# Square-root tables loaded earlier, four copies and one scaling moved, and one set of loads spread over three steps of a trunk kernel

## What was changed

At its start and after the last unit of each feed-forward, ScalarE takes a square root of a constant into an unused column. In the first norm, x tiles 6 and 7 are copied from the transposes by ScalarE instead of VectorE, and the sums of squares of token tiles 0 and 1 are taken earlier in ScalarE's stream. In `pw1` the split of weight chunk 2 stands ahead of the root and the reciprocal, and the preparation of the convolution's constants stands behind the first scaling. In the attention the keys, biases and values of the second pair of heads are issued in steps 0, 1 and 2 instead of all in step -1, and the last value rows of sample 1 in step 1 instead of ahead of step -1.

```diff
--- before.py
+++ after.py
@@ -746,15 +746,17 @@
         sp.wait_ge(S["pe_chunk"], CB["wo"])
         sp.wait_ge(S["evac"], MB["q"] + 12 + 4)
         sp.dma_start(sbias[:], sbd).then_inc(S["sbias_in"], 16)
-        value_rows(1, 2)
         for s in range(-1, UNITS + 3):
             after = sample_keys_of(s)
             if after and after[0] + 1 < NB:
                 sp.wait_ge(S["t_mm"], TURN["ks", *after, PAIRS - 1][0] + 1)
                 key_rows(after[0] + 1, after[1])
-            if s == -1:
+            if s == 0:
                 pair_keys(1)
+            elif s == 1:
                 pair_bias(1)
+                value_rows(1, 2)
+            elif s == 2:
                 pair_values(1)
             kp = prompt_keys_of(s)
             if kp and kp[1] == 2 and kp[0] + 1 < PAIRS:
@@ -1042,6 +1044,10 @@
             act.wait_ge(S[f"f_in{slot}"], count)
             o, a = out_parts(n, g, m, 0)
             nc.scalar.copy(o, a).then_inc(S["f_h"], 1)
+
+        def root_table():
+
+            nc.scalar.activation(rstdT[:, 7:8], eps[:, 0:1], ACT.Sqrt)
 
         def units_start(n, g, kinds=None):
             for what in kinds or KINDS[g]:
@@ -1087,6 +1093,8 @@
             silu(NU - 1)
             out_high(n, g, 1)
             act_high(NU - 1)
+            if g == 1:
+                root_table()
 
         def outputs(n, g):
 
@@ -1144,6 +1152,8 @@
             act.wait_ge(S["x_t"], k + 1)
             nc.scalar.copy(tokens(xT, k)[:, 0:SEQ], ps[:, X_BANK[k], :]).then_inc(S["xa_copied"], 1)
 
+        act.wait_ge(S["consts_ready"], 1)
+        root_table()
         x_tile(0)
         x_tile(1)
         act.wait_ge(S["gain_ready"], 1)
@@ -1151,13 +1161,15 @@
         x_tile(2)
         x_tile(3)
         splits_high(0)
+        x_tile(6)
+        x_tile(7)
         units_start(0, 0, ("A1",))
         terms_high(1)
+        token_sums(0, 1)
         units_start(0, 0, ("SA",))
         splits_high(1)
         units_start(0, 0, ("A2", "SB"))
         terms_high(2)
-        token_sums(0, 1)
         splits_high(2)
         terms_high(3)
         token_sums(2, 3)
@@ -1166,6 +1178,7 @@
         feed_forward(0)
 
         act.wait_ge(S["par_ready"], 1)
+        split_high(CB["pw1"] + 2, 2, SIZE["pw1"])
         std("pw1")
         def conv_out(n):
 
@@ -1177,6 +1190,8 @@
         for ct in range(KD):
             for v in range(2):
                 c = CB["pw1"] + 2 * ct + v + 2
+                if c == CB["pw1"] + 2:
+                    continue
                 split_high(c, c % 4, NEXT_SIZE["pw1"] if ct == KD - 1 else SIZE["pw1"])
             act.wait_ge(S["evac"], MB["pw1"] + 2 * ct + 6)
             nc.scalar.activation(tb[:], tb[:], ACT.Sigmoid, bias=column(ct, B_PW1 + 1)).then_inc(S["glu_done"], 1)
@@ -1627,8 +1642,8 @@
         def sample_part(g):
 
             dve.wait_ge(S["xs_t"], g + 1)
-            if g < 2:
-                dve.wait_ge(S["xa_copied"], 2 * g + 2)
+            if g != 2:
+                dve.wait_ge(S["xa_copied"], 6 if g == 3 else 2 * g + 2)
             o = xT[:, 2 * g:2 * g + 2].rearrange("p k a b -> p k (a b)")[:, :, SEQ:TOK]
             nc.vector.tensor_copy(o, ps[:, XS_BANK[g], 0:2 * SMP].rearrange("p (k n) -> p k n", k=2)
                                   ).then_inc(S["x_ready"], 2)
@@ -1652,7 +1667,7 @@
         sample_part(1)
         x_tiles(2)
         splits_low(0)
-        x_tiles(3)
+        sample_part(3)
         units_start(0, 0, ("A1",))
         units_sums(0, 0)
         sums_of(1)
@@ -1668,14 +1683,18 @@
         feed_forward(0)
 
 
+        split_low(CB["pw1"] + 2, 2, SIZE["pw1"])
         invert_std("pw1")
-        nc.vector.memset(ucat[:, :, 0:30], 0.0)
-        nc.vector.memset(ucat[:, :, UE:UW], 0.0)
-        nc.vector.memset(wR[:, NQ - 1, :, NS - 1:NS], 0.0)
-        for q in range(NQ):
-            n = len(range(q, CW, NQ))
-            nc.vector.tensor_copy(wR[:, q, :, 0:n], par[:, :, W_DW + q:NPAR:NQ])
-        nc.vector.reduce_sum(id32[:], ident[:].rearrange("p (q i) -> p i q", q=NQ), AX.X).then_inc(S["wr_ready"], 1)
+
+        def prepare():
+            nc.vector.memset(ucat[:, :, 0:30], 0.0)
+            nc.vector.memset(ucat[:, :, UE:UW], 0.0)
+            nc.vector.memset(wR[:, NQ - 1, :, NS - 1:NS], 0.0)
+            for q in range(NQ):
+                n = len(range(q, CW, NQ))
+                nc.vector.tensor_copy(wR[:, q, :, 0:n], par[:, :, W_DW + q:NPAR:NQ])
+            nc.vector.reduce_sum(id32[:], ident[:].rearrange("p (q i) -> p i q", q=NQ), AX.X).then_inc(S["wr_ready"], 1)
+
         us = ucat[:, :, 30 + SEQ:UE].rearrange("p k (b t) -> p k b t", b=NB)
 
         def state(half):
@@ -1715,11 +1734,14 @@
             size = NEXT_SIZE["pw1"] if ct == KD - 1 else SIZE["pw1"]
             for v in range(2):
                 c = CB["pw1"] + 2 * ct + v
-                split_low(c + 2, (c + 2) % 4, size)
+                if c > CB["pw1"]:
+                    split_low(c + 2, (c + 2) % 4, size)
                 dve.wait_ge(S["pe_chunk"], c + 1)
                 if ct and v == 0:
                     dve.wait_ge(S["u_ready"], ct)
                 nc.vector.tensor_tensor((ta, tb)[v][:], pair(2 + v), rstd[:], ALU.mult).then_inc(S["evac"], 1)
+                if c == CB["pw1"]:
+                    prepare()
                 if (ct, v) in ((0, 1), (1, 0)):
                     state(ct)
                 if ct and v == 0:
```

## The computation

```python
def trunk(x, conv_prev, kv_bufs, ...):          # called for 512 prompt tokens and for 8 x 8 sample tokens
    for li in range(2):
        x = x + 0.5 * swiglu_ffn(rmsnorm(x, norms[li, 0]), ffn_w_in[li, 0], ffn_w_out[li, 0])
        h = rmsnorm(x, norms[li, 1])
        if li < 1:      # convolution: pointwise, GLU, depthwise over 31 rows, layernorm, silu, pointwise
            y, st = conformer_conv(h, conv_prev[li], ...)
        else:           # dilated sliding-window attention, 3 groups of 8 heads, one merged softmax
            ...
        x = x + y
        x = x + 0.5 * swiglu_ffn(rmsnorm(x, norms[li, 2]), ffn_w_in[li, 1], ffn_w_out[li, 1])
        if li == 0:
            shared = (rmsnorm(x, norm_kv) @ w_kv)...    # K and V, used by the attention
    return rmsnorm(x, norm_final), ...

def rmsnorm(x, g):
    return x * lax.rsqrt(jnp.mean(x * x, axis=-1, keepdims=True) + EPS) * g

def conformer_conv(h, prev, w_pw1, b_pw1, ...):
    a, g = jnp.split(h @ w_pw1 + b_pw1, 2, axis=-1)
    u = a * jax.nn.sigmoid(g)
    ...
```

## Where the time went without the edit

| what | value |
| --- | --- |
| time, median of 3 runs | 2318.85 us |
| the profiled execution's own time | 2321.66 us |
| its span in the profile | 2319.7 us |
| PE (TensorE) busy | 2251.8 us, 97% |
| DVE (VectorE) busy | 1647.9 us, 71% |
| ACT (ScalarE) busy | 892.2 us, 38% |
| POOL (GpSimd) busy | 150.0 us, 6% |
| chain that ended last | PE 82%, DVE 11%, issue 2%, ACT 2%, DMA 1%, SPq 1% |

### Profiler output for the unedited kernel

One profiled execution on the slowest core, in us unless ns is written; L12 is line 12 of the kernel. 1 busy time (PEld: TensorE's weight loads), 2 busy tenths in 40 slices (PEclk: granted clock), 3 DMA queues, 4 the chain that ended last, 5 costly groups with the idle time before them and its releaser, 6 DMA issues.

```text
span 2319.7 us, 41241 instructions
## 1 busy us (share of the span) xinstructions
PE 2251.8 (97%) x17428; PEld 2127.9 (92%) x17428; DVE 1647.9 (71%) x2171; ACT 892.2 (38%) x1165; POOL 150.0 (6%) x195
## 2 busy tenths in 40 slices
PE   6999999999899999999999999999999999999998
PEld 5999999986699999998778999999977779999998
DVE  6984995599779948953348965984446578947963
ACT  6441443221454414432224422443245565423433
POOL 0000000222210000001001000001001100000001
PEclk9999999999899999999999999999999999999999
DMA  4543443544235435432438643532759823233321
GB/s 135 163 152 103 153 157 88 169 128 118 60 111 166 145 100 163 151 93 77 131 112 258 195 123 91 167 120 71 229 154 277 247 80 109 80 93 91 97 82 53
DMA packets 372122, 306.64 MB, mean 132 GB/s; under 512 B 13831, under 2 KB 337423, under 8 KB 371083
## 3 DMA queue, kind: packets, MB, share of 16 engines
q1 hardware_dynamic: 365471, 232.97, 35.0%
q0 software_dynamic: 6464, 71.76, 9.0%
q10 hardware_dynamic: 60, 0.18, 0.0%
HBM read 285.51 MB, written 70.54 MB: 153 GB/s over the span
## 4 chain that ended last, share of the span: by engine, by line
PE 82%; DVE 11%; issue 2%; ACT 2%; DMA 1%; SPq 1%; POOL 0%; DVEq 0%; ACTq 0%
PE ps L1967 29%; PE ps L2023 13%; PE ps L2025 12%; PE ps L2024 12%; DVE cT L1706 3%; PE ps L2401 2%; PE ps L2403 2%; PE ps L2402 2%; DVE cT L1707 1%; PE ps L2446 1%; PE ps L2518 1%; PE ps L2494 1%; PE ps L2529 1%; DVE wHL L1382 1%; DVE hlA L1443 1%
## 5 line engine op out<-in xcount | busy, mean ns | idle before, releaser
L1029 ACT CAST hlS<-blk 128x1024 fp32r<-128x1024 f32 x176 | 184.8, 1054 | 218.6 <-PE ps L2025 176.7
L1967 PE MATMUL ps<-actH,oWA 128*128 128x288 f32 x1408 | 250.2, 296 | 0.0
L1967 PE MATMUL ps<-actH,oWB 128*128 128x288 f32 x1408 | 249.9, 296 | 0.0
L1601 DVE SCALAR_TENSOR_TENSOR cs<-ps,rstd 128x576 f32<-128x576 f32 x64 | 48.5, 757 | 246.7 <-PE ps L1967 246.7
L2023 PE MATMUL ps<-tM,hlA 128*128 128x288 f32 x704 | 212.4, 302 | 3.0 <-DVE hlA L1443 2.4
L1443 DVE TENSOR_TENSOR hlS<-blk,hlS 128x1024 fp32r<-128x1024 f32 x176 | 213.6, 1217 | 2.4 <-ACT hlS L1029 2.4
L2023 PE MATMUL ps<-tE,hlS 128*128 128x288 f32 x704 | 208.7, 297 | 4.1 <-DVE hlS L1443 4.1
L1967 PEld LDWEIGHTS ps<-actH,oWA 128*128 128x128 f32 x1408 | 208.9, 189 | 1.2 <-DVE cs L1505 0.3
L1967 PEld LDWEIGHTS ps<-actH,oWB 128*128 128x128 f32 x1408 | 208.9, 189 | 0.0
L2023 PE MATMUL ps<-tM,hlS 128*128 128x288 f32 x704 | 208.2, 296 | 0.0
L2024 PE MATMUL ps<-tM,hlA 128*128 128x288 f32 x704 | 208.0, 295 | 0.0
(11 more groups left out here) (307 smaller groups left out, 5530.9 us busy)
## 6 DMA issues: line engine op xcount, KB each, us to landing
blk<-in_ffn_w_in SPq DMA_DIRECT2D x352, 256.0 KB, 4.1
raws<-in_ffn_w_out SPq DMA_DIRECT2D x64, 704.0 KB, 4.5
out_kv_sample<-in_cache_kv_w POOLq DMA_DIRECT2D x8, 4064.0 KB, 16.0
out_kv_sample<-in_cache_kv_w POOLq DMA_DIRECT2D x8, 2016.0 KB, 9.4
wst<-in_conv_w_pw SPq DMA_DIRECT2D x24, 512.0 KB, 4.0
wst<-in_w_kv SPq DMA_DIRECT2D x24, 512.0 KB, 3.8
kc<-in_cache_kv_w SPq DMA_DIRECT2D x40, 256.0 KB, 8.0
kc<-in_cache_kv_w SPq DMA_DIRECT2D x8, 1024.0 KB, 6.2
```

The source lines that it names most:

```text
L1029: nc.scalar.copy(o, a).then_inc(S["f_h"], 1)
L1601: nc.vector.scalar_tensor_tensor(px[m % 2], pair(2 + m % 2), 0.5, rstd[:], ALU.mult, ALU.mult).then_inc(S["px_ready"], 1)
L1967: nx = nc.tensor.matmul(outs[t], a, b[:, t, :], start=start and first, stop=stop and b is xh and not first)
```

## On the chip

New time over old: 0.9961, so close to no change.

| | before | after |
| --- | --- | --- |
| median | 2317.95 us (11 runs, 2311.78 to 2322.07) | 2307.51 us (11 runs, 2304.38 to 2314.95) |
| ratio of the times | | 0.9961, 95% interval 0.9949 to 0.9973 |
| span of the profiled execution | 2319.7 us | 2305.4 us |
| PE busy | 2251.8 us, 97% | 2246.0 us, 97% |
| DVE / ACT busy | 1647.9 / 892.2 us | 1647.1 / 892.8 us |

The kernel is faster. The ratio stands for 9.0 us (0.0039 x 2318), with its interval for 6.3 to 11.8 us; the medians lie 10.4 us apart. The profiled executions lie 14.3 us apart, which is more, and has to be taken apart.

A forecast was written before the change was run, and what follows sets the result against it. TensorE, busy for 97% of the span, was taken as the bound, with gains only where it waits. The gains 1.7 + 1.85 + 3.19 = 6.7 us, some perhaps given back, led to 2312.5 us, range 2310.3 to 2316.0 us.

The forecast's parts named there:

- That three waits go, and which: First feed-forward, convolution's first product and attention: TensorE's waits shrink or go, for 1.7, 1.85 and 3.19 us.
- The table loads ahead of the other roots: K/V projection's root, the query's and the final one: their table loads lie under TensorE's work, counted as nothing.
- The first feed-forward, put at 1.7 us: Before about 50 us: two copies leave VectorE, a table load leaves the chain, 1.28 us each, not added in full.
- ScalarE's fuller stream: First feed-forward: copies delay ScalarE's first cast and sums of squares fill its next gap, so gains aren't added in full.
- The convolution, capped at the wait of 1.85 us: Convolution's first product: work moved from ahead of chunk 0's scaling exceeds TensorE's wait, so the gain is 1.85 us.
- The attention, put at 3.19 us: Attention: key-row loads issued some 5 us sooner cover TensorE's wait of 3.19 us; the second pair's keys should just arrive.
- The range, 2310.3 to 2316.0 us: Whole kernel: the span of times given around the forecast of 2312.5 us.
- The sum of 6.7 us: Whole kernel: gains of 1.7 in the first feed-forward, 1.85 in the convolution and 3.19 us in the attention.
- a next wait: Whole kernel: some of the 6.7 us may be given back at the wait that follows; no separate size given.

## Afterwards

### Why the prediction was right in its direction and missed the time

**The main cause.** The kernel is faster because TensorE waits less in three places: the wait for the key rows in the attention and the wait for the scaling of chunk 0 in the convolution's first product are gone, and the waits in the first feed-forward are shorter. Each is seen in a stretch whose two ends lie around it, over ten traces (three of the whole change, two of the kernel before, five of kernels with parts of the change). In the table, unit 1 is the second slice of 128 hidden features in the first feed-forward:

| stretch | old code | new code | gain |
| --- | --- | --- | --- |
| last x transposes to the first product of unit 1 | 29.37 to 29.38 us | 27.13 to 27.28 us | 2.1 to 2.2 us |
| norm sums in the convolution to chunk 2 | 10.19 us | 8.09 to 8.10 us | 2.1 us |
| first key transposes to those of the next sample | 20.78 to 21.36 us | 17.94 to 17.95 us, with a slower clock 19.34 and 19.35 us | 2.8 to 3.3 us, with the slower clock about 1.6 us |

Three smaller steps came with them. The second half of feed-forward 0 is shorter by 0.35 us and its first half longer by 0.1 us in every trace whose first norm is changed. The first unit of feed-forward 2 is shorter by 0.37 us in every trace that has the first norm's or the convolution's part, as VectorE starts there 0.37 us earlier and TensorE's wait of 0.47 us for it is gone. The change of the first norm edits none of these places, and what causes these steps stays open. Together all this is about 7.8 us (2.1 + 2.1 + 3.0 + 0.6). Measured in time, the whole change's ratio was 0.9961, 0.9968 and 0.9963 in three series, 9.0, 7.4 and 8.6 us, and 7.8 us lies in the interval of each (6.3 to 11.8, 4.6 to 10.2 and 5.6 to 11.8 us). Alone, the first norm's part had a ratio of 0.9991, the convolution's 0.9993, each with an interval that just reaches 1, and the attention's 1.0000 in one series and 0.9980 in another. So single parts are shown by their stretches in the traces more than by their times.

**That three waits go, and which: right.** The attention's loads of key rows moved ahead of those for the second pair of heads, whose keys, issued later, arrived in time. The table loads ahead of the other roots were counted as worth nothing, and that holds: from the last output product to the next stage's first, the K/V projection took 160.5 us in all ten traces, five with these loads moved and five without, and the query projection 79.4 us in nine (the tenth, with the loads in the old place, took 77.8 us). The final table load can be judged from the trace of before: it ran from 2308.67 to 2309.95 us while TensorE was summing squares, and the root waited for TensorE until 2310.14 us.

**The first feed-forward, put at 1.7 us: too small.** It gained 2.1 to 2.2 us. The prediction had two pieces of work of 1.28 us each, two copies and the root's table load, and took off 0.9 us for ScalarE's fuller stream. That discount was too large: the two copies and the sums of squares went into gaps of ScalarE. The first weight split started 3.15 us after the last transposes did instead of 4.2 us (23.90 - 19.69), which gave 1.06 us of the copies' 1.28 us, and with the table load gone TensorE's two waits around the scaling matrix went from 0.82 and 0.49 us to none and 0.19 us, another 1.1 us.

On the table load, the Trainium skill (ScalarE: Activation LUTs, What ACT_TABLE_LOAD costs) gives about 1283 ns for a load and about 2.66 us for a switch with the drain that belongs to it. The trace agrees with the first number and shows no drain here: in before, the last sum of squares had been read out at 44.00 us, the load began at 44.02 us and the root at 45.31 us. So this switch took 1.29 us, and the measured number is the one to go by.

**The convolution, capped at the wait of 1.85 us: too small.** It gained 2.09 us. The cap was read from the idle time in the profile of the kernel before, which begins at the modelled end of the transposes (441.03 + 0.98 = 442.01 us). In the kernel after, without a wait, the next product starts 0.23 us ahead of that end (438.97 against 438.22 + 0.98 = 439.20 us). So the idle time shown behind these pipelined transposes is 0.2 us short of what its removal gave. That the work taken from ahead of the scaling is more than the wait was right: the scaling ended 7.00 us behind the start of the norm sums instead of 10.04 us.

**The attention, put at 3.19 us: right at full clock.** The stretch was shorter by 3.27 us between the first two traces, 3.0 us between the means of the traces with full clock there. But in two of five traces with the new order the clock was below full in this stretch (0.86 over 12 us) and 1.4 us of the gain were lost. With the old order, in two of five traces, a slower clock cost little, as TensorE would have waited anyway: 21.08 us at a clock of 0.86 and 21.36 us at 0.76 over 12 us, against 20.78 to 21.21 us.

**The range, 2310.3 to 2316.0 us: failed.** The measured 2307.51 us lies 2.8 us under it. Two steps were wrong. The sum of 6.7 us was short by about 1.1 us: the first feed-forward was put at 1.7 us and gave 2.1 to 2.2 us, the convolution at 1.85 us and gave 2.09 us, 0.6 us came in places that weren't counted, and some was held back for a next wait that didn't come. By itself that would have stayed in the range (2318.85 - 7.8 = 2311.1 us). The step that took the time out of it is that all else was taken to stand still, from a median of three runs.

It doesn't stand still. The unchanged kernel's median was 2317.95, 2321.37, 2321.12 and 2321.94 us in four series, and that of the changed one 2307.51, 2314.55 and 2312.69 us. Two sources are seen. The way from the first product of the convolution to feed-forward 1, where the clock falls to half in stretches, took 247.9 and 244.1 us in two traces of the unchanged kernel, and 244.1 to 249.1 us over all ten traces once the removed wait is added back. And the output products of feed-forward 1 ran at 68.8 instead of 70.5 us a phase in one of three traces of the changed code, 3.4 us together. That one is the trace of the series with the lowest times. Of the 3.5 us between 2311.1 and 2307.51 us, 0.9 us is the lower median of before in that series (2317.95 instead of 2318.85 us). The other 2.6 us would be covered by the quick pace, but whether all executions of the series had it isn't known, as only one was traced, so this part of the cause stays open.

The two profiled executions lie 14.3 us apart, and the pieces nearly add up to it: 8.0 us that belong to the change (here with 3.27 us in the attention), 0.55 us by which x came sooner, 3.4 us of the output products' pace and 2.2 us of the convolution and its layer norm.

### What to carry to other kernels

Price a removed wait by the stretch between two fixed instructions around it, in several traces of either code; here two of three such stretches repeated to 0.15 us and the third to 0.4 us where the clock was full, while executions of one kernel scattered by 5 us and more. When two profiled executions differ by more than the waits explain, profile the unchanged kernel again before giving the rest to the change. Issue loads in the order in which their data are wanted: twelve loads ahead of four urgent ones cost 3 us here.

### What the runs showed of the hardware

- A long run of one kind of matmul, with the same instructions at the same clock, had two paces. A phase of 528 matmuls of 288 columns, each behind a weight load, took 70.3 to 70.5 us (133.5 ns each at 70.5 us) in 78 of the 80 such phases in ten traces, and 68.8 us (130.3 ns each) in two, both of feed-forward 1 in one trace of the changed kernel. The Trainium skill (TensorE: Matmul & The Clock Gate, Back-to-back issue gap) gives the number of columns over 2.4 GHz plus 2.5 ns for a matmul by itself, by which 122.5 ns is an estimate for 288 columns, and says that in a stream of weight loads and matmuls both set the spacing. These phases are such a stream, and both paces lie above the estimate. What sets them apart stays open.
- TensorE's clock fell to its lower level for part of the attention's start in some executions and not in others of the same code, also where no wait for the key rows stood there (0.86 over 12 us in two of three traces of the whole change, full clock in the third).
